# A hybrid DeltaNet, Conformer and expert block on one core: sums kept in PSUM, an eleventh place in the weight ring, and small products moved

## Chip, core and metric

The kernel runs on one core of one Trainium2 chip, in float32. The metric is the device time of one execution in microseconds (us), the median of several runs. TensorE (PE) multiplies matrices and writes to PSUM, VectorE (DVE) and ScalarE (ACT) do elementwise work, GpSimd (POOL) makes constants, and SyncE (SP) issues most of the DMA transfers. A float32 product of TensorE shows as two instructions in the trace, a transpose as one.

## What is computed

One layer over 256 tokens and 16 meta tokens of 1024 channels:

```
hn = rms_norm(h, norm_mix_g)                      # h: 272 x 1024
proj = hn @ w_in                                  # q | k | v | a | b | out-gate | GLU
q, k, v = silu(causal_conv4(q | k | v));  q, k = l2_norm(q), l2_norm(k)
beta = sigmoid(b);  g = -exp(a_log) * softplus(a + dt_bias)
o = chunked_gated_delta_rule(q, k, v, g, beta)    # 4 heads of 128
y_a = (rms_norm(o) * silu(out_gate)) @ w_dn_out
y_b = silu(layer_norm(causal_conv31(glu))) @ w_conv_out + b_conv_out
h = h + (sigmoid(hn @ w_merge + b_merge) gates y_a + y_b) @ w_out
t = rms_norm(h, norm_ffn_g)                       # 256 x 1024
logits = t @ w_router + b_router;  top 4 of 32 experts, softmax over the four
expert e: gate, up = t @ w_gate_up[e] + b; (clip(up) + 1) * min(gate, 7) * sigmoid(1.702 gate) @ w_down[e] + b_down[e]
out = rms_norm(h + sum of the four weighted experts, final_norm_g)
```

w_gate_up is 32 x 1024 x 2048, w_down 32 x 1024 x 1024: 403 MB of the 434 MB that are read.

## The kernel before

The program is written by hand, engine by engine, with semaphores; nothing reorders it. Each engine runs its list in the order written, and a wait holds back all that is behind it on that engine.

**Mixer.** The token rows are in `acc` (2 tiles of 128 x 1024). ScalarE sums their squares, VectorE multiplies the rows by the reciprocal roots into `xn` (L1157, L1158), and TensorE transposes them in 24 pieces (L740) to `hnT`. `project(i)` multiplies one block of 128 output channels in eight steps over `hnT`, 40 blocks in all, through three PSUM banks; `fill` puts the last of them among the small steps of the delta rule. The decay and beta columns (`wab`, 8 columns) are multiplied for the three units of tokens (16, 128, 128) right behind the V projections. `keep_warm` issues products that nobody reads.

**Router.** The four output tiles (`out_tile`) are added to `acc`, turned (`turn_router`), scaled and multiplied by the router's weights (`logits`). `choose(t)` finds the top four of token tile t and a mask. `normed(t)` writes normalized rows to `hN`. TensorE counts each token's slot in its expert for both tiles at once, VectorE makes one-hot matrices of both tiles, and TensorE gathers the tokens of the first block from `hN` by products with them. Counts, the turned weights (`turn_pt`) and the turned gates follow, before the first block.

**Expert blocks.** 33 blocks of 64 slots: one for each expert and a second for the most crowded one, which sits at position 14 and uses its weights in two blocks. A block is `gate_up` (four chunks of weights), a turn of the result (`turn_gu`), biases and the gate on VectorE and ScalarE, `down` (two chunks), and `scatter`, which adds the outputs to the tokens: TensorE writes products to PSUM and VectorE adds them to `acc` (L1560). Between the steps, TensorE turns the weights and gathers the tokens of the next block. After block 0 `output_biases` multiplies gates by the experts' output biases, and VectorE adds these too (L1567).

**Weight ring.** A chunk is 128 x 4096 float32, 2048 KB; an expert has six (`PARTS`). Chunk i goes to place i mod 10 (`PLACES`). `next_load` makes SP wait until the chunk that had the place is used (semaphores `m_gu`, `m_y`) and issues the transfer. The first ten are issued as the mixer frees their memory. SP also loads two copies of the final gains (256 KB each) at position 4, and at the end stores the two tiles.

**End.** The last block is as the others; then VectorE adds, ScalarE squares (L704) and takes roots, VectorE scales by root and gain (L1669).

## Time and profile before

| | us |
|---|---|
| median of 3 runs | 1256.21 (1253.96 to 1259.38) |
| the profiled execution | 1260.58 |
| its span, first to last instruction | 1258.8 |
| TensorE busy in the span | 1215.8 (97%) |
| VectorE, ScalarE busy | 469.9 (37%), 161.6 (13%) |
| blocks' first product to the end of the span | 328.9 to 1258.8 |
| bytes read from HBM | 434 MB, 346 GB/s over the span |

A busy TensorE is not one at its peak, since matmuls are pipelined and their ends are modelled. The chain of work that ended last gives TensorE 78% of the span and DMA 17%. A row of a timeline gives start and length in us, engine, line of the program, operation, output and inputs, and behind the count the idle time before it and what ended it.

### The profile page before, as it was taken

How to read it: one execution, taken by the hardware profiler on the slowest of the kernel's cores; microseconds unless marked ns; L12 is line 12 of the kernel's file. 1: busy time of each engine (PE TensorE's matmuls, PEld its weight loads, DVE VectorE, ACT ScalarE, POOL GpSimd, SP SyncE). 2: the span in 40 equal slices, each digit the busy share in tenths (PEclk: the TensorE clock that was granted, in tenths of full speed). 3: DMA queues.
4: the chain of work that ended last, by engine and by line, in shares of the span. 5: the costliest groups of instructions: out<-in, count | busy, mean ns of one | idle time of the engine just before them, and what ended most of it. 6: DMA issues, size and time to landing. Idle time of an engine off the chain costs nothing.

```text
span 1258.8 us, 14248 instructions
## 1 busy us (share of the span) xinstructions
PE 1215.8 (97%) x5880; PEld 574.1 (46%) x5880; DVE 469.9 (37%) x998; ACT 161.6 (13%) x302; POOL 7.6 (1%) x27
## 2 busy tenths in 40 slices
PE   8999999999999999999999999999999999999996
PEld 6887888875533333333333333333333333333332
DVE  2584797252523332223332222432223432222223
ACT  2231200310101100011110001101001100100002
POOL 2000000000000000000000000000000000000000
PEclk8989998999989999999999999999999999999999
DMA  6323111199589999999999999999999999999993
GB/s 187 134 70 132 68 68 67 68 365 427 220 369 430 425 429 424 430 426 428 428 427 427 427 427 428 428 428 427 427 426 429 427 429 425 429 427 429 427 427 151
DMA packets 45058, 436.39 MB, mean 347 GB/s; under 512 B 6025, under 2 KB 6250, under 8 KB 20378
## 3 DMA queue, kind: packets, MB, share of 16 engines
q1 hardware_dynamic: 44850, 435.31, 82.9%
q8 instruction: 48, 0.79, 0.3%
q10 hardware_dynamic: 136, 0.10, 0.1%
q14 instruction: 24, 0.20, 0.0%
HBM read 434.35 MB, written 1.05 MB: 346 GB/s over the span
## 4 chain that ended last, share of the span: by engine, by line
PE 78%; DMA 17%; DVE 3%; ACT 1%; issue 1%; DVEq 0%; SPq 0%; ACTq 0%
PE psum L719 73%; DMA ring<-in_w_gate_up 16%; PE psum L1054 2%; PE psum L1025 1%; PE psum L1031 1%; DVE ring L1402 1%; DMA acc<-in_x 0%; PE psum L740 0%; DVE ring L1331 0%; DVE ring L1263 0%; ACT ring L518 0%; DVE acc L1669 0%; DVE ring L1259 0%; PE psum L775 0%; DVE work L1541 0%
## 5 line engine op out<-in xcount | busy, mean ns | idle before, releaser
L719 PE MATMUL psum<-ring,work 128*64 128x512 f32 (+2 forms) x3256 | 735.3, 595 | 20.6 <-DMA ring<-in_w_gate_up 18.6
L719 PEld LDWEIGHTS psum<-ring,work 128*64 128x64 f32 (+2 forms) x3256 | 242.4, 139 | 484.3 <-issue 442.8
L1533 DVE COPY work<-psum 128x512 f32<-128x512 f32 x33 | 22.8, 692 | 520.9 <-PE psum L719 520.9
L719 PE MATMUL psum<-ring 128*128 128x256 f32 (+5 forms) x920 | 199.1, 373 | 3.3 <-DVE ring L1395 2.7
L719 PE MATMUL psum<-work 64*128 64x512 f32 (+4 forms) x984 | 191.2, 458 | 4.3 <-DVE work L1359 2.9
L719 PEld LDWEIGHTS psum<-ring 128*128 128x128 f32 (+1 forms) x920 | 165.2, 194 | 31.4 <-DVE ring L1395 3.5
L719 PEld LDWEIGHTS psum<-work 64*128 64x128 f32 (+3 forms) x984 | 84.1, 168 | 68.5 <-issue 60.3
L1560 DVE TENSOR_TENSOR acc<-acc,psum 128x1024 f32<-128x1024 f32 x66 | 77.4, 1213 | 4.8 <-PE psum L719 4.8
L665 ACT ACTIVATE work<-psum 128x512 f32<-128x512 f32 x33 | 19.7, 598 | 402.7 <-PE psum L719 402.7
L685 ACT ACTIVATE work<-psum 128x512 f32<-128x512 f32 x33 | 19.7, 598 | 244.3 <-PE psum L719 244.3
L1541 DVE TENSOR_TENSOR work<-psum,tabE 128x512 f32<-128x512 f32 x62 | 39.9, 686 | 29.3 <-PE psum L1054 29.3
L1528 DVE TENSOR_TENSOR work<-psum,gain 128x512 f32<-128x512 f32 x33 | 22.8, 692 | 75.0 <-PE psum L1025 75.0
L1331 DVE SCALAR_TENSOR_TENSOR ring<-ring,dwc 128x256 f32<-128x256 f32 x120 | 50.1, 479 | 0.8
L1054 PEld LDWEIGHTS psum<-ident,work 128*128 128x128 f32 x264 | 28.3, 141 | 25.5 <-issue 25.1
L681 ACT ACTIVATE work<-work 128x512 f32<-128x512 f32 x33 | 20.8, 631 | 147.8 <-DVE work L1544 147.8
L1054 PE MATMUL psum<-ident,work 128*128 128x128 f32 x264 | 36.3, 280 | 0.2 <-DVE work L1533 0.2
L1025 PEld LDWEIGHTS psum<-ident,work 128*128 128x128 f32 x132 | 13.8, 141 | 26.8 <-issue 26.8
L677 ACT ACTIVATE work<-psum 128x512 f32<-128x512 f32 x33 | 19.7, 598 | 32.9 <-PE psum L719 32.7
L1549 DVE SCALAR_TENSOR_TENSOR work<-work 128x512 f32<-128x512 f32 x33 | 22.9, 693 | 1.1
L1553 DVE TENSOR_TENSOR work<-work 128x512 f32<-128x512 f32 x33 | 22.8, 692 | 1.1
L1025 PE MATMUL psum<-ident,work 128*128 128x128 f32 x132 | 21.6, 287 | 0.0
L1496 DVE TENSOR_SCALAR work<-iota,tabE 128x128 f32<-128x128 f32 (+1 forms) x64 | 19.1, 341 | 0.0
(222 smaller groups left out, 410.6 us busy)
## 6 DMA issues: line engine op xcount, KB each, us to landing
ring<-in_w_gate_up SPq DMA_DIRECT2D x128, 2048.0 KB, 30.3
ring<-in_w_down SPq DMA_DIRECT2D x64, 2048.0 KB, 29.7
ring<-in_w_in SPq DMA_DIRECT2D x6, 2048.0 KB, 8.9
ring<-in_w_merge SPq DMA_DIRECT2D x4, 2048.0 KB, 7.8
ring<-in_w_out SPq DMA_DIRECT2D x2, 2048.0 KB, 13.8
ring<-in_w_conv_out SPq DMA_DIRECT2D x1, 2048.0 KB, 7.7
ring<-in_w_dn_out SPq DMA_DIRECT2D x1, 2048.0 KB, 8.3
acc<-in_x SPq DMA_DIRECT2D x1, 1024.0 KB, 5.5
```

The lines of the kernel that those rows point to most:

```text
L665: nc.scalar.activation(gu_s[:, 0:512].rearrange("p (four c) -> p four c", c=P), pb[0].rearrange("p (c four) -> p four c", c=P), ACT.Copy). ...
L681: nc.scalar.activation(sg[:, :, :], tS[:, :, 0, :], ACT.Sigmoid, scale=1.702).then_inc(S["sig"][0], 1)
L719: return nc.tensor.matmul(o, l, r, start=a, stop=z, **kw)
L1025: last = nc.tensor.transpose(pb[4][:, j * P:(j + 1) * P], xt[:, j * P:(j + 1) * P], ident[:, :])
L1054: last = nc.tensor.transpose(pb[2 + b][:, (f % 4) * P:(f % 4 + 1) * P], gu_s[:, f * P:(f + 1) * P], ident[:, :])
L1331: ins = V.scalar_tensor_tensor(out=ucT[:, c, :], in0=src, scalar=w, in1=ucT[:, c, :], op0=ALU.mult, op1=ALU.add)
L1528: V.tensor_tensor(dst.rearrange("p (c j) s -> p j c s", c=2), pb[4].rearrange("p (j c s) -> p j c s", c=2, s=SLOTS), gain.rearrange("p (c ...
L1533: V.tensor_copy(gu_s[:, 512:1024].rearrange("p (four c) -> p four c", c=P), pb[1].rearrange("p (c four) -> p four c", c=P)).then_inc(S["ev ...
L1541: V.tensor_tensor(tS[:, f, :, :], pb[2 + b].rearrange("p (f g s) -> p f g s", f=FT // 2, g=2), bias[:, f, :].unsqueeze(3).to_broadcast([P, ...
L1549: V.scalar_tensor_tensor(out=hid[:, :, :], in0=tS[:, :, 1, :], scalar=1.0, in1=tS[:, :, 0, :], op0=ALU.add, op1=ALU.mult).then_inc(S["a"][ ...
L1553: V.tensor_tensor(hid[:, :, :], hid[:, :, :], sg[:, :, :], ALU.mult).then_inc(S["hid"][0], 1)
L1560: V.tensor_tensor(a, a, psum[:, b:b + 2, :], ALU.add).then_inc(S["add"][0], 1)
```

## The change

The places of the ring become eleven: the separate tensor `work` joins the ring, `hN` and some other buffers go, and chunk 10 (part 4 of the second expert) is loaded behind the last out product. The sums over experts stay in PSUM: `scatter` accumulates into banks 6, 7 (tile 0) and 2, 3 (tile 1), which the output biases open and which nothing else writes in the blocks; the residual rows are added by a product with the identity in blocks 20 to 23, and `turn_gu` goes to banks 0 and 1. The tokens are gathered from `acc`, and the root of the row stands in the one-hot matrix. The first rows are multiplied by a diagonal of reciprocal roots on TensorE, which turns and scales them; the square sum of tile 0 moves to VectorE, and x comes in two transfers. Each of the 24 decay products stands behind a step of a V projection. Slots and the first gather go by token tile. The last block is a block of its own (`closing_block`), whose last gate_up and down chunks come in two halves and whose gate is computed in halves; the final gains are loaded behind all chunks, and the stores are halves of tiles.

On TensorE, between the last V projections and the GLU projections, before:

```order
L719 MATMUL psum<-ring,early 128x272 x4
L719 MATMUL psum<-ring 128x272 x8
L719 MATMUL psum<-ring 16x8 x8
L719 MATMUL psum<-ring 128x8 x16
L719 MATMUL psum<-ring 128x272 x64
```

and now, from the end of the third V projection on:

```order
L782 MATMUL psum<-ring 128x272
L782 MATMUL psum<-ring 128x8
L782 MATMUL psum<-ring 128x272
L782 MATMUL psum<-ring 128x8
L782 MATMUL psum<-ring,early 128x272 x4
L782 MATMUL psum<-ring 128x272 x72
```

The products of 8 columns, which stood together, alternate with projection steps; the last V projection and the GLU follow without them.

On TensorE, from the last turn of the router to the first block (`early` holds the ones, the triangle and now the one-hot matrices), before:

```order
L978 MATMUL psum<-ident,acc 128x128 x4
L719 MATMUL psum<-early 128x128 x3
L719 MATMUL psum<-work 128x32 x4
L719 MATMUL psum<-early 128x128 x7
L719 MATMUL psum<-msk,early 128x32 x3
L719 MATMUL psum<-early,msk 32x128 x2
L719 MATMUL psum<-early 128x128 x2
L719 MATMUL psum<-work 128x64 x16
L719 MATMUL psum<-ident,work 128x32
L719 MATMUL psum<-early,work 128x32
L1031 MATMUL psum<-ident,work 128x128 x2
L1123 MATMUL psum<-ident,gat 32x128 x2
```

and now:

```order
L1050 MATMUL psum<-ident,acc 128x128 x4
L782 MATMUL psum<-msk,early 128x32
L782 MATMUL psum<-early 128x256
L782 MATMUL psum<-ring 128x32 x4
L782 MATMUL psum<-early,acc 128x64 x8
L782 MATMUL psum<-early 128x256
L782 MATMUL psum<-msk,early 128x32 x2
L782 MATMUL psum<-early,msk 32x128 x2
L782 MATMUL psum<-early 128x256
L782 MATMUL psum<-early,acc 128x64 x8
L782 MATMUL psum<-ring 64x512 x8
L782 MATMUL psum<-ident,ring 128x32
```

The gather (128x64) is split in two halves of eight products, the first ahead of tile 1's mask, and block 0 (64x512) begins before the counts.

On TensorE, from the second half of block 0's down products into block 1, before:

```order
L1025 MATMUL psum<-ident,work 128x128 x4
L719 MATMUL psum<-ring,work 64x512 x8
L719 MATMUL psum<-work 128x512 x4
L719 MATMUL psum<-ring,work 64x512 x32
L719 MATMUL psum<-work 128x512 x2
```

and now:

```order
L1112 MATMUL psum<-ident,ring 128x128 x4
L782 MATMUL psum<-ring 64x512 x8
L782 MATMUL psum<-ring,early 128x256 x8
L782 MATMUL psum<-ring 64x512 x32
L782 MATMUL psum<-ring 128x512 x2
```

Four bias products of 512 columns, each pair of which waited for VectorE's adds, have become eight of 256.

The diff, cut to what the text speaks of:

```diff
-PLACES = 10
+PLACES = 11
+RESIDUAL = 20
...
-        place = [ring[:, at * CHUNK:(at + 1) * CHUNK] for at in (0, 1, 2, 3, 8, 9, 4, 5, 6, 7)]
+        place = [ring[:, at * CHUNK:(at + 1) * CHUNK] for at in (0, 1, 2, 3, 8, 9, 4, 5, 6, 7, 10)]
...
+        def total_at(t):
+            return psum[:, 6:8, :] if t == 0 else psum[:, 2:4, :]
...
# SP
             load(0, 4, 0)
+            load(1, 4, 1)
...
+            def load_fine(p, part, e, rest):
...
+                sp.dma_start(dst[:, 0:cut, :], rows_[:, 0:cut, :]).then_inc(s_part[i % PLACES], 16)
+                sp.dma_start(dst[:, cut:2 * cut, :], rows_[:, cut:2 * cut, :]).then_inc(rest, 16)
...
+                if p == E - 1 and part in (3, 5):
+                    load_fine(p, part, e, s_fine[part // 4])
...
-                if p == 4:
...
-                        sp.dma_start(dst, src.to_broadcast([P, 512])).then_inc(s_gf, 16)
-            tail(sp, further(sp), NB, all_parts, lambda n: None)
+            tail(sp, further(sp), NB, all_parts, load_gains)
# TensorE
-                    src = xmn[0:META, k * P:(k + 1) * P] if n == META else xn[:, (c0 - META) // P, k * P:(k + 1) * P]
-                    last = nc.tensor.transpose(pb[k][:, c0:c0 + n], src, ident[0:n, 0:n])
+                    src, by = (xm[0:META, k * P:(k + 1) * P], diagm) if n == META else (acc[:, t, k * P:(k + 1) * P], diag[:, t, :])
+                    last = mm(pb[k][:, c0:c0 + n], src, by)
...
-                project(i)
+                project(i, decay_sum(i - V0) if i < V0 + 3 else lambda k: None)
...
+            def first_gather(t):
+                wait(pe, MAIN, "oh", 0, t + 1)
+                for k in range(KT):
+                    last = mm(pb[4][:, k * SLOTS:(k + 1) * SLOTS], natural(acc[:, t, :])[:, k // 2, k % 2, :], oh[:, t, :],
+                              t == 0 and k == 0, t == NT - 1 and k == KT - 1)
...
-            def scatter(S, n, t, w, y, bank):
+            def scatter(S, n, t, last_of_all=False):
...
-                    last = mm(pb[bank + c][:, :], w[r, t * P:(t + 1) * P], y[r, :])
+                    last = mm(total_at(t)[:, c, :], pT[r, n % 2, t * P:(t + 1) * P], y_s[r, :], False, last_of_all)
...
+            def residual(t, c):
+                mm(total_at(t)[:, c, :], ident[:, :], acc[:, t, c * 512:(c + 1) * 512], False, False)
...
             def expert(n):
-                if n > 1:
-                    pe.wait_ge(m_add, 2 * n - 2)
-                gate_up(MAIN, n, p, xg)
+                gate_up(MAIN, n, p, xg, {1: counts_and_weights} if n == 0 else {})
+                if n == 0:
+                    turn_gates()
...
+            def closing_block(n):
...
+                    if q == KT // 2 - 1:
+                        scatter(S, n - 1, 0)
+                        scatter(S, n - 1, 1)
...
+                        if k == KT - 1 and p == E - 1:
+                            pe.wait_ge(s_fine[0], 16)
...
+                for f in range(FT):
+                    if f % 4 == 0:
+                        pe.wait_ge(m_hh, closing(n) + f // 4 + 1)
+                        landed(pe, p, 4 + f // 4)
+                    if f == 6 and p == E - 1:
+                        pe.wait_ge(s_fine[1], 16)
# VectorE
-            for t in range(NT):
-                V.tensor_scalar(xn[:, t, :], acc[:, t, :], st[:, 4 + t:5 + t], None, ALU.mult).then_inc(s_xn, 1)
+            for t in range(NT):
+                V.tensor_scalar(diag[:, t, :], ident[:, :], st[:, 4 + t:5 + t], None, ALU.mult).then_inc(s_xn, 1)
...
-                if n > 0:
-                    add(MAIN, n - 1, 0)
-                    add(MAIN, n - 1, 1)
-                    v.wait_ge(m_add, 2 * n)
...
+            def scaled_rows(n):
...
+                        V.scalar_tensor_tensor(out=acc[:, t, c * 512:(c + 1) * 512], in0=total_at(t)[:, c, :], scalar=st[:, 22 + t:23 + t],
+                                               in1=gain_row(n, c), op0=ALU.mult, op1=ALU.mult).then_inc(s_f4, 1)
```

## Rows read from the trace of the kernel before

**Rows 1.** The page: GB/s moved in each of 40 equal slices.
```profile
GB/s 187 134 70 132 68 68 67 68 365 427 220 369 430 425 429 424 430 426 428 428 427 427 427 427 428 428 428 427 427 426 429 427 429 425 429 427 429 427 427 151
```

**Rows 2.** The chain that ended last: start us, us, what; two blocks, the end.
```profile
813.05 1.03 PE psum L1054 x8
...
839.93 1.03 PE psum L1054 x8
...
1188.22 41.72 DMA ring<-in_w_gate_up
1229.99 4.71 PE psum L719 x20
```

**Rows 3.** Windows: busy us (x instructions) of each engine, PEclk, DMA share, GB/s.
```profile
324.20:334.30 10.10, 9.59 (x54) 5.54 (x55) 8.46 (x38) 0.64 (x2) 0.00 (x0) 0.83 0.01 2
...
364.00:367.50 3.50, 3.50 (x14) 1.04 (x12) 0.41 (x2) 0.00 (x0) 0.00 (x0) 0.62 0.39 164
```

**Rows 4.** Timeline of the first turn, VectorE and TensorE.
```profile
10.35 1.41 DVE L1157 TENSOR_SCALAR ring<-acc,st 128x1024 f32<-128x1024 f32 x2
...
12.56 5.23 PE L740 MATMUL psum<-ident,ring 16*128 16x16 f32 x24 [0.75 <-DVE ring L1158]
```

**Rows 5.** Windows: first projections, decay products, the steps after them, block 1.
```profile
18.44:21.91 3.47, 3.47 (x8) 2.65 (x9) 0.00 (x0) 0.35 (x1) 0.00 (x0) 0.50 0.51 77
...
70.20:75.40 5.20, 5.20 (x49) 5.16 (x49) 3.29 (x5) 2.39 (x2) 0.00 (x0) 0.78 0.77 245
75.40:80.01 4.61, 4.61 (x12) 3.51 (x12) 4.32 (x11) 3.28 (x6) 0.00 (x0) 0.51 0.49 183
...
361.41:366.65 5.24, 5.24 (x15) 1.54 (x16) 1.79 (x6) 0.60 (x1) 0.00 (x0) 0.50 0.76 319
```

**Rows 6.** Timeline from the router to block 0, TensorE and VectorE.
```profile
319.64 1.81 PE L719 MATMUL psum<-early 128*128 128x128 f32 x14
...
323.57 3.68 PE L719 MATMUL psum<-work 128*128 128x64 f32 x32
...
327.29 0.69 DVE L1611 TENSOR_TENSOR work<-psum,gain 128x512 f32<-128x512 f32 x1 [1.01 <-PE psum L719]
...
328.90 15.65 PE L719 MATMUL psum<-ring,work 128*64 128x512 f32 x64 [0.51 <-ACT work L710]
```

**Rows 7.** Timeline: SP's issues by released places, output biases, block 1's first products.
```profile
334.29 3.76 SPq L394 DMA_DIRECT2D ring<-in_w_down  x2
...
356.84 4.64 PE L719 MATMUL psum<-work 32*128 32x512 f32 x8
...
361.41 16.54 PE L719 MATMUL psum<-ring,work 128*64 128x512 f32 x64
...
367.83 3.77 SPq L394 DMA_DIRECT2D ring<-in_w_down  x2
```

**Rows 8.** Timeline of the last block and the end.
```profile
1233.69 0.69 DVE L1533 COPY work<-psum 128x512 f32<-128x512 f32 x1 [17.09 <-PE psum L719]
1234.63 1.09 PE L1054 MATMUL psum<-ident,work 128*128 128x128 f32 x8
1235.33 1.29 DVE L1541 TENSOR_TENSOR work<-psum,tabE 128x512 f32<-128x512 f32 x2 [0.95 <-PE psum L1054]
...
1236.65 0.43 DVE L1544 TENSOR_SCALAR work<-work 128x512 f32<-128x512 f32 x1
...
1239.58 3.65 PE L719 MATMUL psum<-ring,work 128*64 128x512 f32 x16 [0.56 <-ACT work L670]
...
1248.25 1.99 PE L719 MATMUL psum<-work 64*128 64x512 f32 x8 [0.85 <-ACT work L685]
1249.42 2.35 DVE L1560 TENSOR_TENSOR acc<-acc,psum 128x1024 f32<-128x1024 f32 x2 [4.80 <-PE psum L719]
```

**Rows 9.** Timeline of block 1: end of the gated product, start of the down products.
```profile
382.48 0.69 DVE L1553 TENSOR_TENSOR work<-work 128x512 f32<-128x512 f32 x1
...
383.27 1.08 PE L719 MATMUL psum<-ring,work 128*64 128x512 f32 x4
```

More of the change, by code:

```diff
@@ L187, in build @@
+        dwc = early[:, 5 * P:5 * P + WIDE * CT]
+        ab = early[:, 6 * P:6 * P + 24].rearrange("p (u h) -> p u h", u=3)
         gain2 = sb("gain2", [P, KT])
@@ L290, in landed, with gain_row, closing @@
             eng.wait_ge(s_part[i % PLACES], 16 * (i // PLACES + 1))
+        def total_at(t):
+            return psum[:, 6:8, :] if t == 0 else psum[:, 2:4, :]
+        def gain_row(n, c):
+            return place[PARTS * (position(n) + 1) % PLACES][:, c * 512:(c + 1) * 512]
+        def closing(n):
+            return 2 * (n - (NB - 1))
         def last_block(p):
@@ L443, in next_load @@
                     sp.wait_ge(m_y, 2 * last_block(used) + its_part - 3)
-                load(p, part, e)
-            next_load(1, 4, 1)
+            def next_load(p, part, e):
+                released(chunk(p, part))
+                if p == E - 1 and part in (3, 5):
+                    load_fine(p, part, e, s_fine[part // 4])
+                else:
+                    load(p, part, e)
             next_load(1, 5, 1)
@@ L761, in project @@
                               k == 0, k == KT - 1)
+                    between(k)
                 last.then_inc(s_proj, 1)
@@ L1030, in turn_pt, with gate_up @@
                 for t in range(NT):
-                    last = nc.tensor.transpose(pb[5][:, t * P:(t + 1) * P], og[:, t, :], ident[:, :])
+                    last = nc.tensor.transpose(pb[5][:, t * P:(t + 1) * P], og[t], ident[:, :])
                 last.then_inc(S["pt"][0], 1)
-            def gate_up(S, n, p, src):
+            def gate_up(S, n, p, src, between={}):
                 wait(pe, S, "xg", n)
                 for q in range(KT // 2):
+                    if q in between:
+                        between[q]()
                     landed(pe, p, q)
@@ L1117, in _ @@
[L1117 to L1127 removed]
+                    scatter(MAIN, n, t, True)
@@ new lines, in counts_and_weights, with turn_gates @@
+            def counts_and_weights():
+                pe.wait_ge(s_nov, 1)
+                mm(pb[6][:, 0:E], nov[:, 2, :], ident[0:E, 0:E])
+                mm(pb[6][:, E:2 * E], nov[:, 2, :], tri[0:E, 0:E]).then_inc(s_ov, 1)
+                turn_pt(MAIN, 0)
+            def turn_gates():
+                pe.wait_ge(s_gt, 2)
+                for t in range(NT):
+                    for i in range(4):
+                        last = mm(pb[2][i * E:(i + 1) * E, t * P:(t + 1) * P], gat[:, t, :], ident[:, :])
+                last.then_inc(s_gtt, 1)
@@ L1128, in _ @@
+            for n in range(NB - 1):
                 expert(n)
-            tail(pe, further(pe), NB, expert, last_scatter)
+            closing_block(NB - 1)
+            tail(pe, further(pe), NB, closing_block, last_scatter)
         @block.vector
@@ L1590, in _, with closing_block @@
-            v.wait_ge(s_pos, 2)
+            def closing_block(n):
+                S = MAIN
+                if n >= NB:
+                    onehots(S, n)
+                    xg_copy(S, n, xg)
+                gu_copy(S, n)
+                bias = table(n)[:, 0:2 * FT].rearrange("p (f g) -> p f g", g=2)
+                for b in range(2):
+                    f = slice(b * FT // 2, (b + 1) * FT // 2)
+                    now = closing(n) + b + 1
+                    wait(v, S, "t", n, b + 1)
+                    V.tensor_tensor(tS[:, f, :, :], pb[b].rearrange("p (f g s) -> p f g s", f=FT // 2, g=2),
+                                    bias[:, f, :].unsqueeze(3).to_broadcast([P, FT // 2, 2, SLOTS]), ALU.add).then_inc(S["tb"][0], 1)
+                    wait(v, S, "tb", n, b + 1)
+                    V.tensor_scalar(tS[:, f, 0, :], tS[:, f, 0, :], 7.0, None, ALU.min).then_inc(m_hd, 1)
+                    V.tensor_scalar(tS[:, f, 1, :], tS[:, f, 1, :], 7.0, -7.0, ALU.min, ALU.max).then_inc(m_hd, 1)
+                    wait(v, S, "t", n, 2)
+                    v.wait_ge(m_hd, 3 * now - 1)
+                    V.scalar_tensor_tensor(out=hid[:, f, :], in0=tS[:, f, 1, :], scalar=1.0, in1=tS[:, f, 0, :],
+                                           op0=ALU.add, op1=ALU.mult).then_inc(m_hd, 1)
+                    v.wait_ge(m_hd, 3 * now)
+                    v.wait_ge(m_hs, now)
+                    V.tensor_tensor(hid[:, f, :], hid[:, f, :], sg[:, f, :], ALU.mult).then_inc(m_hh, 1)
```

362 lines of the change are left out of this document (204 added, 158 removed).

## Prediction

> **What bounds the kernel now.** I read the transfer rate over the span first [rows 1]. From about 370 us to the end the queues move 424 to 430 GB/s without a pause: the weights of the 32 experts. A chunk (2048 KB, 2.097 MB) costs 2.097 / 428 GB/s = 4.9 us there, so an expert of six chunks costs 29.4 us. Next the chain of waits [rows 2]. A block's turns begin at 813.05 and 839.93: TensorE needs 26.88 us a block, less than the transfers do. At the end the chain is a landing: the last gate_up chunk was issued at 1188.22, took 41.72 us, and TensorE went on at 1229.99. So the end is the end of an unbroken stream of transfers plus what TensorE, VectorE and ScalarE still do behind it: 1258.80 - 1229.99 = 28.8 us. I then looked for where the stream is not unbroken [rows 3]. Between 324.2 and 334.3 the DMA engines are idle (share 0.01: all ten places full, block 0 has given none back) and between 364 and 370 they are partly idle (0.39). What starts the first block earlier, fills these holes, takes bytes from the stream or shortens the 28.8 us comes off the time one to one. What makes TensorE or VectorE cheaper inside blocks 2 to 31 does not.
>
> **The change part by part.** All sums are against the profiled execution, 1260.58 us (span 1258.8); the median of the three runs, 1256.21, is 4.4 us below it. I take savings from the one and subtract them from the other.
>
> A, **the first turn**: VectorE's three scalings from 10.35 on and 24 transposes from 12.56, 5.23 us [rows 4], become a square sum of tile 0 on VectorE, two small diagonals, and 24 matrix products. Such a product is two instructions; fourteen of 128 columns took 1.81 us [rows 6], so 48 take at most 6.2 us, 1.0 more than the transposes. The square sum is about as long as an add of that size, 1.2 (half of 2.35 [rows 8]), and with a root's round trip the diagonals are ready some 0.5 us before the scalings were. The clock decides the sign: behind the transposes the first projections ran at half clock (granted 0.50, 18.44 to 21.91 [rows 5]), which alone loses 1.7 us. If products keep 2.4 GHz, with the transposes' own slowing, the gain is up to 2.6; if not, the loss is 1.0. I take 1.5: the three falls in rows 5 followed transposes, 8-column products and the output biases of 32 rows, and none followed a run of products of 128 rows and 128 columns.
> The Trainium skill (TensorE: Matmul & The Clock Gate, section Terms) calls the transpose mode four times faster for FP32. That speaks against this step; in the trace it is twice (third rival), and by the rule A would be -14 and the sum 5.7.
>
> B, **the decay products**: 48 instructions of 8 columns stand together from 70.20 to 75.40, 5.20 us, and the clock falls in them (0.78 there, 0.51 in the 4.61 us after) [rows 5], which costs the ten projection instructions there about 2.3 us. Cost before: 7.5 us. Now each stands behind a projection step of 272 columns. Their weight loads remain: 32 of 128 columns at 0.115 (32 of the gather's took 3.68 [rows 6]) and 16 small ones, 4.0 us. If loads hide wholly behind 272 columns the cost is near 1.2. B is 3.5, between 3.0 and 6.3; I take the low side because a load and a product alternate and only one load can run ahead. The next limit is TensorE itself; no engine waits on these products before 107 us.
>
> C, **router to block 0**: the first gather (32 instructions, 3.68 us from 323.57) is split, half of it now before tile 1's choice. VectorE then no longer idles 1.01 us before it writes the gathered tokens at 327.29, and block 0 no longer waits from 327.98 to 328.90 for counts, turns and copies, which move into it [rows 6]. 1.0 + 0.8 = 1.8; bounds 1.0 and 2.4.
>
> D1, **the eleventh place**: one more chunk is loaded in the idle 10.1 us before 334.3 [rows 3], so every later chunk lands 4.9 us earlier against block 0. It lands about 4.9 us behind the tenth, well before the first place is given back. Cover: the idle stretch; without it, nothing is gained.
>
> D2, **the second hole**: issues resume at 334.29 and block 1's first quarter gives the seventh chunk's place at 367.83 [rows 7]: 33.5 us against six chunks of 4.9, 4.1 us dry. Eleven places keep that spacing, and only a shorter block 0 closes the hole. The output biases (356.84 to 361.41, 4.57 us, with VectorE adding between) become eight products in two row strips without adds: 1.7 if strips overlap fully, 4.6 if not at all; I take 2.2. Against it stand 0.8 for counts and weights and 0.5 for turned gates, now inside block 0. Net 1.1. Block 1 began at half clock (0.50, 361.41 to 366.65 [rows 5]); at full clock its first quarter ends some 2.3 us earlier. D2 is 0 to 3.3; I take 1.6.
>
> E, **the final gains**: two loads of 256 KB leave the stream at position 4 and go behind the last chunk: 0.52 MB / 428 = 1.2 us [rows 1]. They land under the last block's arithmetic.
>
> F, **the closing block**. Counted from 1229.99 [rows 2, 8]: before, the down products start at +9.59 and the scatter at +18.26. Now the last gate_up chunk comes in halves, so 8 instructions (half of 3.65) instead of 16 follow it, the scatter of the block before is done earlier, and the gate works in halves: copy 0.7, turns 0.5, bias 0.65, two clips of half 0.43, two products of half 0.69, hops 0.2, so down starts at +5.0, and the scatter at +5.0 + 7.1 + 0.85 = +12.9. The last half chunk lands near +9.8 and is needed at +10.3: half a microsecond of cover. Gain 5.3. Sums stay in PSUM, so the adds (2.35 us for two) leave and the first squares start 1.2 earlier; the last store has half the bytes, 0.4. F = 6.9; 5.0 to 7.5.
>
> At nothing: the sums in PSUM take VectorE's 2.35 us off each block, beside work that TensorE bounds; four residual products add under 1 us each to blocks 20 to 23, where TensorE runs ahead of the stream. SP's queue now waits for the order table, which is written inside block 0; the eleventh chunk and the first refill are ahead of that wait, and the stream is busy with them.
>
> Sum: 1.5 + 3.5 + 1.8 + 4.9 + 1.6 + 1.2 + 6.9 = 21.4. On the profiled execution 1239.2; on the median **1234.8**.
>
> **The rivals.** *The clock stays as it was*: half clock behind the first turn and into block 1. A is -1.0, D2 about 0.2: 1234.8 + 2.5 + 1.4 = 1238.7. For it: three such stretches stand in rows 5, and small products remain. Against: the instructions that preceded two of them are gone.
> *The eleventh place does not help*: its chunk is queued behind the last out product and part 4 of expert 0; if it lands after the first release, D1 is lost: 1239.7. Against: over 10 us of idle stand there, and 5 are needed.
> *Transposes are four times cheaper than products*: then the 24 turns take 4 x 5.23 = 20.9 us, 15.7 more, and the time is 1250.5. Against: eight transposes of a block took 1.03 us [rows 2], 0.13 each, and a product 0.26 [rows 6], twice, not four times.
> This is the rule of the Trainium skill's Terms entry, named under A; the trace disagrees.
> *Slower: TensorE's block gets longer*. The place is the VectorE line to the gated product: it ends at 382.48 + 0.69 = 383.17, and the down products start at 383.27 [rows 9], so whatever lengthens that line lengthens the block. At 26.88 us a block, TensorE could begin the last quarter at 361.41 + 31 x 26.88 + 10.3 (three quarters) = 1205.0, 25.0 before the landing; with the stream 7.7 earlier, 17.3 are left, 0.56 us a block. From 1.45 us a block on ((21.4 + 6.3 + 17.3) / 31) the kernel is slower than before by over 0.5%; at 1.5 it gives 1234.8 + 46.5 - 17.3 = 1264. For it: ScalarE now reads the gathered tokens at a step of two, and banks 0 and 1 take the turns. Against: both stand outside that line or keep its waits, and VectorE loses 2.35 us of adds.
>
> **How the numbers follow.** Forecast 0.76, clock 0.11, place 0.04, four times 0.03, slower 0.03, other 0.03. Low terms sum to -1.0 + 3.0 + 1.0 + 4.9 + 0 + 1.2 + 5.0 = 14.1, 1242.1; high ones to 2.6 + 6.3 + 2.4 + 4.9 + 3.3 + 1.2 + 7.5 = 28.2, 1228.0. The three runs spread by 5.4 us, so some 2 to 4 us go on either side: 1225 to 1246. That takes in the first two rivals. A measurement of this kernel can tell about 0.5%, 6.3 us, from no change: faster than that 0.93, within it 0.04, slower 0.03.
>
> **What would show it.** A: clock at full from 15 to 22 us. B: no fall of the clock between the V projections and the GLU projections, which start 3 to 4 us earlier. C: block 0 some 7 us earlier. D1: a shorter idle before the first release. D2: a dry stretch below 4 us near block 1. E: no transfer of gains in the early blocks. F: the last gate_up landing to the end in about 22 us. Wrong it would be if TensorE, not a landing, ended the last waits, or if the stream paused in the blocks.

## The result and the profile after

The changed kernel takes 1247.65 us (median of 6 runs, 1247.42 to 1249.90) beside 1255.35 us for the kernel before on the same chip (6 runs, 1253.96 to 1259.38): ratio 0.9924, 95% interval 0.9905 to 0.9943. In a second group of runs on another chip it was 1247.69 against 1257.44, 0.9914 (0.9882 to 0.9946). So it is faster, by 0.5 to 1.2%. But it is 12.9 us slower than the forecast of 1234.8, and 1.7 us above the upper end of the range, 1246: 21.4 us were promised, 7.7 came. The profiled execution after has 1248.25 us, span 1246.5; the spans differ by 12.3 us, since the profiled execution of before stood 5.2 us above its median.

The chain of waits of the changed kernel (start us, us, what), from block 0 on:

```profile
329.96 4.21 PE psum L782 x20
...
1192.08 4.71 PE psum L782 x20
...
1209.64 16.11 PE psum L782 x72
1225.77 0.69 DVE ring L1681
1226.46 0.61 DVE ring L1723
1228.63 7.11 PE psum L782 x32
1235.83 0.61 ACT ring L762
1236.48 2.01 PE psum L782 x8
1238.49 0.89 issue
1239.38 1.12 ACT ring L768 x2
```

Block 0 begins at 329.96, where it began at 328.90 [rows 2, 6]: taken together, everything ahead of the stream brought nothing, it lost 1.06 us. And no landing stands on the end any more: TensorE runs 16.11 us without a wait from 1209.64 on. That is the first of the two signs by which the prediction said that it would be wrong. The last gate_up half was issued at 1176.35 and landed 45.1 us later, at 1221.5 (transfers of that moment: issue, KB, us to landing):

```profile
ring<-in_w_gate_up SPq DMA_DIRECT2D x1, 1024.0 KB, 45.1
```

Windows of the changed kernel (busy us of PE, PEld, DVE, ACT, POOL with their instructions, PEclk, DMA share, GB/s): the first turn; the V projections with the decay products; the mixer from its first triangular solve to the first product of the output tiles; three falls of the clock in it (a fall is a stretch with a granted clock of 0.50); the two holes of the stream.

```profile
11.81:19.50 7.69, 7.69 (x49) 6.50 (x48) 1.50 (x3) 2.30 (x5) 0.00 (x0) 1.00 1.05 295
...
53.12:70.90 17.78, 17.78 (x101) 13.33 (x99) 8.48 (x13) 5.12 (x7) 0.00 (x0) 1.00 0.34 119
...
123.27:288.59 165.32, 159.68 (x972) 141.41 (x973) 105.47 (x254) 27.95 (x55) 0.00 (x0) 0.95 0.35 130
...
158.55:165.38 6.83, 6.83 (x24) 5.93 (x23) 6.72 (x18) 0.00 (x0) 0.00 (x0) 0.50 0.01 2
185.86:192.68 6.82, 6.82 (x23) 5.92 (x23) 6.71 (x18) 0.00 (x0) 0.00 (x0) 0.50 0.00 0
...
264.36:267.77 3.41, 3.38 (x8) 2.77 (x9) 3.41 (x3) 0.00 (x0) 0.00 (x0) 0.50 0.99 423
...
330.00:336.00 6.00, 6.00 (x30) 2.37 (x32) 1.65 (x11) 0.38 (x1) 0.00 (x0) 1.00 0.44 128
354.00:360.00 6.00, 5.86 (x35) 2.20 (x36) 1.92 (x6) 0.06 (x1) 0.00 (x0) 1.00 0.85 279
```

The same view of the kernel before: its mixer, and the one fall in it.

```profile
124.58:285.46 160.88, 154.95 (x973) 137.53 (x974) 104.97 (x254) 27.96 (x55) 0.00 (x0) 0.98 0.35 130
...
206.23:213.05 6.82, 6.82 (x25) 6.10 (x25) 6.68 (x18) 0.00 (x0) 0.00 (x0) 0.50 0.00 0
```

The falls at 15, 73, 329 and 360 us of before [rows 5] are gone, and the mixer, whose program the change does not touch, is 4.44 us longer: two falls of 6.8 us and one of 3.4 instead of one. With the starts of these rows the span divides as follows.

| stretch | before, us | after, us | measured | forecast |
|---|---|---|---|---|
| start to the first solve of the mixer | 124.58 | 123.27 | -1.31 | -5.0 (A, B) |
| mixer, to the first product of the output tiles | 160.88 | 165.32 | +4.44 | 0 |
| output tiles and router, to block 0 | 43.44 | 41.37 | -2.07 | -1.8 (C) |
| block 0 to the last gate_up landing | 901.04 | 891.52 | -9.52 | -7.7 (D1, D2, E) |
| that landing to the end of the span | 28.86 | 25.02 | -3.84 | -6.9 (F) |
| sum | | | -12.30 | -21.4 |

### The profile page after: what moved, and what is told of

Its sections match the earlier page's. It is cut to its first block, busy times and chain, and to the rows that moved or that the text cites. A ratio compares the mean times of both kernels' runs of the same rounds, so it can differ in the third digit from the quotient of the medians.

```text
span 1246.5 us, 14190 instructions
## 1 busy us (share of the span) xinstructions
PE 1211.9 (97%) x5900; PEld 574.6 (46%) x5900; DVE 394.1 (32%) x927; ACT 160.0 (13%) x299; POOL 7.6 (1%) x27
## 4 chain that ended last, share of the span: by engine, by line
PE 84%; DMA 11%; DVE 3%; ACT 1%; issue 0%; SPq 0%; DVEq 0%; ACTq 0%
PE psum L782 79%; DMA ring<-in_w_gate_up 11%; PE psum L1143 2%; PE psum L1112 1%; PE psum L1118 1%; DMA ring<-in_conv_dw_w 0%; DVE ring L1474 0%; DVE ring L1545 0%; DVE ring L1406 0%; DVE acc L1744 0%; PE psum L1050 0%; DVE ring L1402 0%; PE psum L840 0%; DVE ring L1421 0%; DVE ring L1689 0%
## 5 line engine op out<-in xcount | busy, mean ns | idle before, releaser
L782 PE MATMUL psum<-ring 128*64 128x512 f32 (+10 forms) x4888 | 1045.5, 523 | 21.2 <-DMA ring<-in_w_gate_up 9.3
L782 PEld LDWEIGHTS psum<-ring 128*64 128x64 f32 (+5 forms) x4888 | 471.8, 155 | 546.9 <-issue 485.0
L1681 DVE COPY ring<-psum 128x512 f32<-128x512 f32 x33 | 22.8, 691 | 511.4 <-PE psum L782 511.4
L709 ACT ACTIVATE ring<-psum 128x512 f32<-128x512 f32 x33 | 19.7, 598 | 387.3 <-PE psum L782 387.3
L1676 DVE TENSOR_TENSOR ring<-psum,gain 128x512 f32<-128x512 f32 x32 | 22.1, 692 | 144.3 <-PE psum L1112 144.3
L782 PE MATMUL psum<-acc,early 128*64 128x512 f32 x256 | 62.0, 605 | 0.0
L1474 DVE SCALAR_TENSOR_TENSOR ring<-ring,early 128x256 f32<-128x256 f32 x120 | 50.1, 478 | 0.8
L732 ACT ACTIVATE ring<-psum 128x512 f32<-128x512 f32 x32 | 19.1, 597 | 238.6 <-PE psum L782 238.6
L1689 DVE TENSOR_TENSOR ring<-psum,tabE 128x512 f32<-128x512 f32 x60 | 38.6, 686 | 28.4 <-PE psum L1143 28.4
L1143 PEld LDWEIGHTS psum<-ident,ring 128*128 128x128 f32 x264 | 28.3, 141 | 24.9 <-issue 23.7
L1143 PE MATMUL psum<-ident,ring 128*128 128x128 f32 x264 | 36.3, 280 | 0.2 <-DVE ring L1681 0.2
L1112 PEld LDWEIGHTS psum<-ident,ring 128*128 128x128 f32 x128 | 13.4, 141 | 26.0 <-issue 26.0
L724 ACT ACTIVATE ring<-psum 128x512 f32<-128x512 f32 x32 | 19.1, 597 | 32.9 <-PE psum L782 32.7
L1112 PE MATMUL psum<-ident,ring 128*128 128x128 f32 x128 | 21.0, 287 | 0.0
```

What stands on the lines that cost most here:

```text
L709: nc.scalar.activation(gu_s[:, 0:512].rearrange("p (four c) -> p four c", c=P), pb[0].rearrange("p (c four) -> p four c", c=P), ACT.Copy). ...
L724: nc.scalar.activation(xt.rearrange("p (q two c) -> p q two c", two=2, c=P), natural(pb[4]), ACT.Copy).then_inc(S["gc"][0], 1)
L782: return nc.tensor.matmul(o, l, r, start=a, stop=z, **kw)
L1112: last = nc.tensor.transpose(pb[4][:, j * P:(j + 1) * P], xt[:, j * P:(j + 1) * P], ident[:, :])
L1143: last = nc.tensor.transpose(pb[b][:, (f % 4) * P:(f % 4 + 1) * P], gu_s[:, f * P:(f + 1) * P], ident[:, :])
L1474: ins = V.scalar_tensor_tensor(out=ucT[:, c, :], in0=src, scalar=w, in1=ucT[:, c, :], op0=ALU.mult, op1=ALU.add)
```

## The experiments

The kernels ran on several chips; each ratio is to runs of the kernel before on the same chip. Where a stage is in question, it is compared by its own length in the profile.

**The kernel before once more.** 

> The kernel before, unchanged, profiled a second time. First theory (the falls of the clock land in other gaps from execution to execution): the granted clock falls to 0.5 in other stretches than 15.1 to 21.9, 73.1 to 79.9, 206.2 to 213.1 and 359.8 to 366.7, and the span is up to 5 us below 1258.8, towards the median of 1255.4. Second theory (the falls belong to the program's work at these places): the same stretches within a microsecond, and a span of 1258 to 1259.

It took 1260.37, span 1258.7. Windows, clock in the column of 0.50:

```profile
15.00:21.70 6.70, 6.06 (x18) 3.92 (x17) 1.19 (x3) 2.26 (x3) 0.00 (x0) 0.50 0.77 179
...
73.00:79.70 6.70, 6.70 (x23) 5.65 (x23) 5.26 (x12) 4.84 (x8) 0.00 (x0) 0.50 0.68 259
...
206.10:212.80 6.70, 6.70 (x24) 6.05 (x25) 6.56 (x18) 0.00 (x0) 0.00 (x0) 0.50 0.00 0
```

Every fall is back within 0.3 us of its place: the second theory, it seemed. But other executions of this kernel do not agree. Twenty of them, with the mean granted clock of each, go from 1253.05 us at 0.992 to 1262.71 at 0.985, and a straight line through them has 1.1 us for each 0.001 of clock and accounts for 89% of the variance: how much of an execution runs at half clock is most of this kernel's spread. The changed kernel's eleven runs lie at 0.989 to 0.992.

**The changed kernel once more.** 

> The changed kernel, unchanged, beside the three others of this group on their chip. Two executions of the kernel before had their falls of the clock within 0.3 us of the same places, so: theory (falls belong to the program), three falls, near 158, 186 and 264, block 0 near 330.0 and a span of 1246 to 1247. Rival (an edge of a microsecond decides them): a fall of 3.4 us near 37.5 as in the two runs with a changed end, block 0 near 331.7, span near 1248.

Block 0 at 330.00, span 1246.0, falls at 158.3 and 185.7 (6.8 us each), and 3.4 us at 213.0 in place of 264.4. The theory held for two falls. The rival's fall near 37.5 did come in the profiles of three other kernels below, whose program is the same up to the last block, and block 0 stood at 331.7 in two of them and at 329.8 in the third, whose first fall in the mixer was shorter (3.4 us). So a program has its weak places, and which of them an execution falls at changes.

**The first turn by transposes again.**

```diff
-src, by = ... acc[:, t, k * P:(k + 1) * P], diag[:, t, :]
-last = mm(pb[k][:, c0:c0 + n], src, by)
+src = ... xn[:, t, k * P:(k + 1) * P]
+last = nc.tensor.transpose(pb[k][:, c0:c0 + n], src, ident[0:n, 0:n])
```

> The changed kernel with the first turn as in the kernel before: rows scaled on VectorE and 24 transposes in place of 48 products with diagonals. Theory (a turn of 272 columns costs 0.96 us by products and 0.65 by transposes, and half clock behind the transposes gives back the difference): the first projection starts near 18.4 instead of 20.2, the clock falls from about 15 to 22, and the first sums of squares start at 34.8 to 35.2 as in both kernels; the time is within 1 us of the changed kernel's. Rival (the prediction's: the products are worth 1.5 us): the sums of squares start 1.5 us later than 35.05, time 1 to 2 us more.

1246.42 us (4 runs, 1244.01 to 1248.01), 0.9898 (0.9854 to 0.9941). The first projection starts at 18.88, and behind it the clock is low:

```profile
15.50:22.30 6.80, 6.16 (x19) 4.03 (x18) 1.19 (x3) 2.26 (x3) 0.00 (x0) 0.50 0.75 172
```

Block 0 starts at 330.30 against 329.96. The products are worth 0.3 us here, not 1.5: the fall that they avoid is paid for by 7.69 us of products in place of 5.25 of transposes. And these 5.25 us are partly at half clock, since the fall begins at 15.5, inside the transposes. The kernel of "The same in the kernel before", further on, has the same program up to 150 us and no fall there; its transposes:

```profile
12.63 4.28 PE L740 MATMUL psum<-ident,ring 16*128 16x16 f32 x24 [0.82 <-DVE ring L1167]
```

Its first sums of squares start at 32.39 against 35.05 in the changed kernel.

**The decay products together again.**

```diff
-project(i, decay_sum(i - V0) if i < V0 + 3 else lambda k: None)
+project(i)
...
+for u in range(3):
+    for k in range(KT):
+        decay_sum(u)(k)
```

> The changed kernel with the 48 instructions of the decay products together again behind the V projections. Theory (spread, they are worth 1.3 us on TensorE: 78.25 against 79.59 us from the first sums of squares to 116): the fall near 73 is back, the output projections start near 125.6 instead of 124.2, and block 0 moves by the same unless a fall in the solve is lost or won by it, so 1248 to 1250. Rival (the prediction's B): 3.5 us, 1250.5 to 1251.5.

1247.74 us (6 runs, 1244.89 to 1250.32), 0.9921 (0.9891 to 0.9951): the same as the changed kernel. In its profile the fall near 74 lasts 3.4 us instead of 6.8, the mixer begins at 123.00 against 123.27, and block 0 at 328.00. Both theories priced the part too high: with a short fall, the spread form loses 0.3 us up to the mixer. Why shows in the window from 53.12 to 70.90 above: from the square sum ahead of the three V projections to the one behind them TensorE takes 17.7 us (53.45 to 71.17), and 11.45 in the kernel before (53.40 to 64.85). The spread products cost 6.3 us, more than the 5.20 that they took together at a falling clock [rows 5].

**Products in the gaps of the mixer.** In both kernels TensorE waits 0.97 us at three levels of the solve (gaps 1 to 3), and 2.4 us for the gated convolution (gap 4). In the kernel before, from TensorE's timeline (each row is what follows a gap):

```profile
158.95 2.28 PE L719 MATMUL psum<-work 16*16 16x8 f32 x24 [0.97 <-DVE work L1359]
183.13 2.00 PE L719 MATMUL psum<-work 128*128 128x64 f32 x16 [0.97 <-DVE work L1359]
...
206.01 3.50 PE L719 MATMUL psum<-work 128*128 128x64 f32 x16 [0.97 <-DVE work L1359]
262.35 5.45 PE L719 MATMUL psum<-ring 128*128 128x256 f32 x24 [2.39 <-DVE ring L1395]
```

and in the changed kernel:

```profile
157.63 26.55 PE L782 MATMUL psum<-ring 16*16 16x8 f32 x184 [0.97 <-DVE ring L1502]
185.15 24.63 PE L782 MATMUL psum<-ring 128*128 128x64 f32 x144 [0.97 <-DVE ring L1502]
210.74 5.51 PE L782 MATMUL psum<-ring 128*128 128x64 f32 x32 [0.97 <-DVE ring L1502]
...
264.38 32.95 PE L782 MATMUL psum<-ring 128*128 128x256 f32 x124 [2.38 <-DVE ring L1538]
```

```diff
+def warm(count):
+    for _ in range(count):
+        mm(pb[7][P // 2:P, 2 * P:4 * P], ones[:, 0:P // 2], ones[:, :].unsqueeze(1).to_broadcast([P, 2, P]))
 for l in range(N_LVL):
+    if l in (2, 4, 6):
+        warm(4)
     pe.wait_ge(s_lyv, solved)
...
+    if m == PROJ_BANKS:
+        warm(10)
     pe.wait_ge(s_cm, m - PROJ_BANKS + 1)
```

> The changed kernel with products of ones whose result nobody reads, 128 rows by 64 columns and 256 wide: four ahead of each of the three gaps of 0.97 us where a level of the triangular solve begins (157, 184, 210), ten ahead of the gap of 2.39 us (262). Theory (the clock falls after these gaps): no fall between 150 and 280, and block 0 starts 4 to 5 us earlier, near 325 to 326; in the time 1.5 to 4.5 us. Rival (the falls come from the small products of 4 x 16 and 2 x 32 columns behind the gaps): the falls stay within 2 us of their places, block 0 starts at 330 to 332, and the time is that of the changed kernel or up to 1 us more.

1245.48 us (4 runs, 1243.09 at a mean clock of 0.999 to 1246.84), 0.9895 (0.9851 to 0.9939). The windows: the mixer, and the one fall that this execution has ahead of its end.

```profile
125.05:285.94 160.89, 160.89 (x1017) 140.59 (x1018) 105.10 (x254) 27.93 (x55) 0.00 (x0) 1.00 0.36 135
38.50:41.90 3.40, 3.40 (x9) 2.57 (x8) 1.29 (x1) 1.11 (x1) 0.00 (x0) 0.50 1.05 406
```

No fall in the mixer, and 160.89 us for it instead of 165.32: the falls followed the gaps. The 22 added products are not free. Their rows at gap 1 and gap 4:

```profile
158.38 1.94 PE L782 MATMUL psum<-early 128*64 128x256 f32 x8
...
258.93 4.53 PE L782 MATMUL psum<-early 128*64 128x256 f32 x20
```

They take twice the gaps that they fill, 1.9 us in place of 0.97 and 4.5 in place of 2.4. Block 0 starts at 327.31, not at 325 to 326, since this execution fell at 38.5 instead (its mixer begins 1.8 us later).

**The same in the kernel before.** The same edit as in the last one.

> The kernel before with the same products of ones in its four gaps (158, 182, 205, 260); nothing else is changed. Theory (a fall in the mixer follows one of these gaps, and the changed kernel only has more of them): the fall at 206 to 213 is gone and no other comes in its place before 329, so block 0 starts 2 to 3.4 us earlier than 328.9, time 2 to 3 us below the kernel before. Rival (a fall won in one place is lost in another): another fall of 3.4 to 6.8 us between 30 and 300, block 0 within 1 us of 328.9.

Windows:

```profile
15.00:21.90 6.90, 6.26 (x30) 4.76 (x31) 1.73 (x4) 2.26 (x3) 0.00 (x0) 1.00 0.78 170
71.40:74.80 3.40, 3.40 (x11) 2.72 (x11) 3.33 (x10) 2.48 (x5) 0.00 (x0) 0.51 1.04 398
206.20:213.00 6.80, 6.80 (x41) 6.21 (x40) 4.99 (x13) 0.47 (x1) 0.00 (x0) 1.00 0.01 2
```

The fall at 206 is gone and block 0 starts at 324.67, 4.2 us earlier. But the mixer took 160.88 us with that fall, and takes as much without it. What made block 0 early is the part ahead of the edit, where this execution had no fall at 15 and a short one at 71: its first solve stands at 120.32, against 124.58 in the profile of before. In the time nothing can be told: the medians are 1255.27 (10 runs) and 1258.30 (17), but the interval of the ratio, 0.997 to 1.0012, takes in no change.

That the fall at 206 was free does not follow. The mixer divided at its gaps (at the first product of the program behind each, us) shows what each fall and each filling costs:

| mixer of | falls at gap 1, 2, 3, 4 (us long) | to gap 1 | 1 to 2 | 2 to 3 | 3 to 4 | from 4 | all |
|---|---|---|---|---|---|---|---|
| kernel before | 0, 0, 6.8, 0 | 34.37 | 24.18 | 22.88 | 56.34 | 23.11 | 160.88 |
| decay products together | 3.4, 6.8, 3.4, 0 | 34.37 | 25.86 | 25.58 | 54.71 | 23.10 | 163.62 |
| changed kernel, second profile | 6.8, 6.8, 3.4, 0 | 34.37 | 27.50 | 25.58 | 54.72 | 23.10 | 165.27 |
| changed kernel | 6.8, 6.8, 0, 3.4 | 34.36 | 27.52 | 25.59 | 53.64 | 24.21 | 165.32 |
| kernel before, gaps filled | none | 35.20 | 25.02 | 23.09 | 55.03 | 22.54 | 160.88 |

A fall of 6.8 us costs 3.3 us behind gap 1 and 2.7 behind gaps 2 and 3; one of 3.4 costs 1.1 to 1.7. VectorE hides none of them wholly: it is busy 6.7 of 6.8 us behind all three. The shortest stretch of each column among the unfilled kernels adds up to 158.2 us, an estimate of the mixer with no fall and nothing added. So the fall at 206 cost 2.7 us, the added products cost 2.7 us too (the first two stretches, without a fall in either form, are 0.83 and 0.84 longer), and the two cancel. In the changed kernel the filling takes away falls that cost 7.1 us and puts these 2.7 in their place. The other three filled mixers, too, took 160.89 us. Fewer products in a gap were not tried.

**Ten places again.**

```diff
-PLACES = 11
+PLACES = 10
...
-            load(1, 4, 1)
+            next_load(1, 4, 1)
```

> The changed kernel with ten places again; everything else stays. Theory (the eleventh place is filled in the dry stretch before block 0 gives its first place back): the chunk that landed at 332.06 is issued at 333.7 and lands near 341.2, every later one lands 4.9 to 5.5 us later, so 1252.5 to 1253.2 against 1247.65. Rival (the dry stretch is set by the releases alone, and the place only moves the wait): the last gate_up chunk lands within 1 us of 1221.5, and the time stays at 1247 to 1249.

1251.51 us (7 runs, 1250.73 to 1254.41), 0.9946 (0.9929 to 0.9963), span 1251.9. The stream of this kernel ahead of and behind the first release, by windows:

```profile
324.00:330.00 6.00, 4.72 (x38) 4.25 (x36) 4.58 (x20) 0.13 (x1) 0.00 (x0) 1.00 0.36 156
330.00:336.00 6.00, 6.00 (x30) 2.40 (x32) 1.63 (x11) 0.38 (x1) 0.00 (x0) 1.00 0.25 57
```

156 and 57 GB/s, where the changed kernel moves 423 and 128. Block 0 starts at 329.99, as in the changed kernel, and the last gate_up half lands at 1226.7 against 1221.5. The eleventh place is worth 5.2 us at that landing, and 3.9 between the medians (the two ran on different chips); the rival is out.

**The scatter out of the last block's first products.**

```diff
-pe.wait_ge(m_ye, n)
...
 for q in range(KT // 2):
-    if q == KT // 2 - 1:
-        scatter(S, n - 1, 0)
-        scatter(S, n - 1, 1)
     landed(pe, p, q)
...
+pe.wait_ge(m_ye, n)
+scatter(S, n - 1, 0)
 turn_gu(S, n)
+scatter(S, n - 1, 1)
```

> The changed kernel with the eight scatter products of block 31 taken out of the last block's gate_up products: four stand behind them while the rows are copied, four behind the turns, and the wait for block 31's copied output moves with them. Theory (TensorE's own queue ends the last block's gate_up at 1225.7, 4.2 us behind the landing at 1221.5): the down products start 1.3 to 1.9 us earlier against that landing, so 1245.8 to 1246.4. Rival (the landing or the lines of VectorE and ScalarE behind it set the start of the down products): nothing moves, 1247.3 to 1248.

1246.03 us (4 runs, 1243.18 to 1248.28), 0.9889 (0.986 to 0.9917). This kernel's last gate_up half lands at 1222.7. Its chain, from the last products ahead of the turns on:

```profile
1217.79 8.15 PE psum L782 x36
1225.94 0.60 PE psum L1143 x4
...
1228.83 7.11 PE psum L782 x32
1236.03 0.61 ACT ring L762
1236.63 0.77 issue
1237.40 2.01 PE psum L782 x8
```

The down products start 6.1 us behind that landing instead of 7.15, and the end follows it in 23.9 instead of 25.0: 1.0 of the 1.3 to 1.9 expected. TensorE's queue was the bound, and still is: the 36 instructions of 8.15 us begin when the quarter before the last lands (1217.75) and run 3.2 us past the last landing. A new wait is in sight: 0.77 us in which the scatter has its operands. The trace's register instructions show TensorE's comparison for the last branch from 1233.45 to 1237.34.

**VectorE makes the last copy.**

```diff
-nc.scalar.activation(y_s, pb[5][:, :], ACT.Copy).then_inc(m_ye, 1)
+V.tensor_copy(y_s, pb[5][:, :]).then_inc(m_ye, 1)
```

> The changed kernel with the last copy of the expert's output done by VectorE, so that ScalarE goes through the program's last branch ahead of it. Theory (ScalarE's path from the load of the number of further blocks over the branch to the first square, 1235.85 to 1239.38, stands on the end, while the scatter that the square needs is done near 1237.7): the first square starts 1.5 to 1.8 us earlier against the end of the down products, so 1245.8 to 1246.2. Rival (the square waits for the scatter, and VectorE's copy of 0.68 against ScalarE's 0.60 is on the path): 1247.6 to 1247.8.

1247.63 us (4 runs, 1244.83 to 1248.76), 0.9901 (0.9872 to 0.9931). The end comes 23.9 us behind the landing (1223.1) instead of 25.0. The first square follows the scatter in 1.2 us, as expected, but then the chain reads:

```profile
1230.30 7.11 PE psum L779 x32
1238.23 3.08 issue
1241.57 1.41 DVE acc L1744 x2
```

Now VectorE goes through its branch behind the copy (comparison at 1238.16, its next instruction at 1241.31) and is late itself.

**ScalarE's copy behind the branch.**

```diff
 def final_roots(n):
+    closing_copy(n)
...
 if n >= NB:
+    closing_copy(n - 1)
```

> The changed kernel with ScalarE's last copy of the expert's output moved behind the program's last branch, so that the branch is gone through under the down products. Theory (the branch is what the first square waits for: 2.8 us from the comparison at 1236.61 to the square at 1239.38): the square follows its scatter, some 1.3 us behind the start of the scatter instead of 2.9, and the end follows the last gate_up landing in 23.3 to 23.6 us instead of 25.0; 1245.9 to 1246.4 on the time. Rival (ScalarE is late for the scatter's second half or for its function table): 25.0 stays.

1244.51 us (4 runs, 1243.32 to 1246.01), 0.9898 (0.9859 to 0.9937). The end comes 23.3 us behind the landing (1220.4), 1.7 less. The square now follows the first half of the scatter:

```profile
1234.78 0.61 ACT ring L766
1235.43 1.15 PE psum L787 x4
1236.60 1.12 ACT ring L773 x2
```

**All four edits.** The gaps filled, the scatter moved, ScalarE's copy behind the branch, and

```diff
+more = further(pe)
 closing_block(NB - 1)
-tail(pe, further(pe), NB, closing_block, last_scatter)
+tail(pe, more, NB, closing_block, last_scatter)
```

> Four edits together on the changed kernel: products of ones in the four gaps of the mixer, the scatter of block 31 behind the last gate_up products, ScalarE's last copy behind the branch, and TensorE's load of the number of further blocks ahead of the last block. Theory (TensorE's queue, ScalarE's branch and the clock in the mixer cost 1.1 to 1.9, 1.6 and 2.7 us of the changed kernel): block 0 starts near 327.3, the end follows the last gate_up landing in 21.3 to 22.3 us, time 1240.5 to 1242.5. Rival (the edits hide one another, as VectorE's branch did when it took the copy): the end stays 23.9 us behind that landing, time 1243 to 1245.

1243.16 us (6 runs, 1242.36 to 1246.56), 0.9895 (0.9865 to 0.9926). Block 0 at 327.23, last gate_up half landed at 1218.5, the end 22.3 us behind it: the forecast for the end is met, and the time, 0.7 us above its range, lies in the rival's.

```profile
1224.60 7.11 PE psum L787 x32
1231.80 0.61 ACT ring L766
1232.44 1.15 PE psum L787 x4
```

**All four edits, without the first two parts of the change.**

> The four edits together, with the first turn by scaling and transposes and the decay products together behind the V projections, both as in the kernel before; so the changed kernel without its first two parts, and with the gaps of the mixer filled. Theory (products cost the first turn 7.7 us against 5.2, the spread decay products 6.3 us against 5.2, and the clock that they save is about that): falls near 15 and 72 come back, the one near 38 may go, block 0 starts within 1.0 us of the 327.2 that it has with both parts, and the time is 1242 to 1244. Rival (the prediction's A and B, 1.5 + 3.5): block 0 near 332.2, time 1247 to 1248.5.

1241.51 us (6 runs, 1240.54 to 1243.92), 0.9857 (0.9826 to 0.9888): the lowest of the study, and below both kernels (the changed one had 0.9924 and 0.9914). The interval overlaps that of the four edits with both parts, so the times alone do not part these two. Block 0 starts at 324.57, 2.7 us earlier than with both parts, and not 5 us later. It has no fall near 38. With both parts the first solve starts at 124.96 with that fall (all four edits) and at 123.27 without it (the changed kernel); here it starts at 122.31, so 1.7 of the 2.7 is that fall and 1.0 the old forms. Windows of this execution: no fall at 15, one at 71.5.

```profile
15.00:21.90 6.90, 6.26 (x32) 4.71 (x31) 1.56 (x4) 2.39 (x4) 0.00 (x0) 1.00 0.79 176
71.50:78.30 6.80, 6.80 (x20) 5.40 (x20) 6.58 (x14) 4.40 (x7) 0.00 (x0) 0.50 0.58 218
```

Theory and rival both miss: with transposes a fall at 15 comes in some executions only, and where it does not come the old first turn is the shorter one (4.28 us here too, against 7.69). The end is worse in this execution, 24.3 us behind the landing (1215.8) instead of 22.3: the second half of the scatter begins 1.5 us late and takes 2.1 us at half clock. Why was not tried.

## Why the prediction was wrong, step by step

On the profiled spans 9.1 us of the 21.4 are missing: 4.4 in the mixer, which the prediction put at nothing, 3.7 in A and B, 3.1 in F, with 2.1 given back by C, D and E. Another 4.6 lie between the spans and the medians.

- **A, the first turn: mis-sized.** The step is "48 take at most 6.2 us". They took 7.69: a group of one tile row of 272 columns costs 0.96 us, two instructions of 16 rows among four of 128. The other side of the comparison was off too: the 5.23 us of transposes [rows 4] lie partly in the fall that begins at 15.1, and at full clock they take 4.28. So products cost 3.4 us more, not 1.0, 1.8 times as much. With a start 0.75 us earlier (11.81 against 12.56) and full clock behind it, the sums of squares stand where they stood; 0 to 0.3 us instead of 1.5, and a loss where the fall at 15 does not come. The Trainium skill (TensorE: Matmul & The Clock Gate, Terms) has transposes four times faster for FP32, which these rows don't bear out.
- **B, the decay products: mis-sized.** The step is "4.0 us" for the spread form; 6.3 was measured. A load and a product of 8 columns between wide products cost 0.22 us where the load has 128 columns and 0.34 where it has 16. In the two profiles of the table 1.3 us are left of 5.0, for A and B together; against a short fall, less than nothing. The signs that the prediction named for A and B (full clock from 15 to 22, no fall behind the V projections) both came: the falls went as forecast, and the price paid for that was mis-sized.
- **The mixer: the term that was missing.** "At nothing" counted only work that the change touches. But the clock fell behind three gaps of the mixer instead of one, 17 us instead of 6.8: 4.4 us. The rival "the clock stays as it was" looked at the old places only. Filling the gaps showed that the falls follow them. Why gaps 1 and 2 have a fall in the changed kernel and not in the one before stays open: with the fall at 15 brought back, or a short one at 74, they still had theirs.
- **C: right**, 2.07 against 1.8; 1.9 of it lie between the start of the last turns for the router (317.23 before, 320.19 after) and block 0. No run takes its parts away one by one.
- **D1: right**, 4.9 forecast, 5.2 by the run with ten places. **D2 and E: a little small.** 9.5 - 5.2 = 4.3 us against 2.8, taken together and not apart. The output biases take 2.26 us (forecast 2.2), block 1 starts at full clock, and the second hole shrinks: 279 GB/s from 354 to 360, where before 164 stood from 364 to 367.5 [rows 3].
- **F, the closing block: two steps failed.** "8 instructions instead of 16 follow" the last landing: at 1221.5 TensorE was still in the scatter, with all 16 of the last quarter behind that, since the forecast followed the landing and not TensorE's queue (from the last landing that it waited for on the chain, at 1192.08, it takes 33.7 us to the copy of the rows at 1225.77). The down products start at +7.15 instead of +5.0, 2.15 us. And "the first squares start 1.2 earlier" did not see ScalarE's branch. Before, it lay beside VectorE's adds (the branch at 1248.29, the add done at 1250.65, the square at 1251.00), which the change removed; then it stood on the end, 1.7 us. The runs that take each away give back 1.0 us at the start of the down products and 1.7 at the end, and both with TensorE's load moved 2.7. The other 1.1 us of the 2.15 no run gives back; half of it follows from the landings, since the 24 instructions ahead of the last half take 5.5 us and the two landings lie 4.95 us apart.
- **The base.** Savings read in one execution at a mean clock of 0.986 were taken off a median. The parts that remove falls (A, B, the clock in D2) save nothing in an execution that has none: the kernel before has runs of 1253 to 1256 us at 0.991 to 0.993, and in the execution with one short fall ahead of the mixer its first solve started at 120.32, 2.95 us ahead of the changed kernel's. Of the 12.3 us between the spans 7.7 are left between the medians.
- **The rivals.** "The clock stays as it was" did not come as stated, the old falls went and new ones came. "The eleventh place does not help" and "four times cheaper" are out by the runs above, "slower" did not come: the block stays at 26.9 us.

What stays open: what decides in which execution, and at which gaps, the clock falls was not tried.

## What to carry to other kernels

Price an edit that saves clock by its full work at full clock, since the fall that it avoids may not come, and look for the next gap of TensorE that can take its place. Idle gaps filled with products that nobody reads kept the clock up here, at a price: they ran longer than the gaps and cost 2.7 us, against 7.1 that the removed falls had cost. Before calling anything free because a total did not move, divide the total: here a fall and its cure cost the same and hid each other. When work behind the last landing is cut, follow each engine's own queue through the new order, with its branches, because what lay beside the removed work is now on the path. Before believing a saving of 0.5%, look at how far the profiled execution stands from its own median, and why.

## What the runs showed of the hardware

- A comparison with branch takes 0.05 us on ScalarE and 0.07 on VectorE by its own record, but the next instruction comes 2.8 us (1236.61 to 1239.38) and 3.1 us later, though its inputs were done at 1237.6 and 1240.9; TensorE's record lasts 3.4 to 3.9 us. The Trainium skill (Advanced Engine Details and Errata, Control Flow Timing) has about 108 ns for a comparison with branch; the first records agree with its order of size, the delay of the next instruction doesn't.
- Two executions of one program can have the same falls of the clock within 0.3 us of their places, and a third has others: falls at 15.1 and 73.1 in two profiles of the kernel before, none at 15 and a short one at 71.4 in a kernel with the same program up to 150 us.
- A fall of 3.4 us behind a gap of the mixer cost 1.1 to 1.7 us, one of 6.8 us 2.7 to 3.3, though VectorE was busy 6.7 of 6.8 us beside it.
- In four profiles with products in the four gaps of the mixer it had no fall; in every profile without them it had at least one.
